# MLP2 in eighths of its hidden columns, with seven block products in every other chunk of the up-projection

**Profile.** How to read it: one execution, slowest core, us unless ns; L and a number is a source line. 1 busy time by engine, 2 the same in 40 slices (tenths; PEclk the granted TensorE clock), 3 DMA queues, 4 the chain that set the end, 5 groups by cost and what they waited for, 6 DMA issues and landing times.

```text
span 2082.8 us, 23150 instructions
## 1 busy us (share of the span) xinstructions
PE 2025.4 (97%) x8897; PEld 1642.6 (79%) x8897; DVE 1283.4 (62%) x1314; ACT 1038.0 (50%) x1369; POOL 112.6 (5%) x215
## 2 busy tenths in 40 slices
PE   3999989999999999999999999999999999999998
PEld 1777568888888888887788888888888888888887
DVE  7989877657665555556556656655555555554555
ACT  3333535445444444554666755555444544544544
POOL 0000012001101100100100100000000000000000
PEclk9999999999999999999999999999999999999999
DMA  9999998868776656765556555566666666656663
GB/s 399 411 385 376 337 363 268 291 229 282 265 240 192 217 196 193 221 209 165 178 176 210 171 187 171 183 186 205 226 191 186 239 201 185 232 201 190 208 217 120
DMA packets 225782, 484.39 MB, mean 233 GB/s; under 512 B 17648, under 2 KB 32432, under 8 KB 216848
## 3 DMA queue, kind: packets, MB, share of 16 engines
q1 hardware_dynamic: 217552, 469.56, 66.2%
q0 software_dynamic: 6960, 9.97, 1.7%
q10 hardware_dynamic: 1168, 3.46, 0.4%
HBM read 459.84 MB, written 2.10 MB: 222 GB/s over the span
## 4 chain that ended last, share of the span: by engine, by line
PE 86%; DVE 6%; DMA 6%; ACT 2%; issue 0%; ACTq 0%; DVEq 0%
PE ps L545 27%; PE ps L547 27%; PE ps L546 27%; DVE scr L1422 2%; DMA raw<-in_w_mod 2%; DMA raw<-in_fnet_w 2%; DVE w_low L1410 2%; DMA raw<-in_w_mlp_in 1%; DVE scr L1437 1%; PE ps L600 1%; ACT w_high L987 1%; PE ps L617 1%; PE ps L641 0%; PE ps L613 0%; DMA qk_moved<-in_g_out_fox 0%
## 5 line engine op out<-in xcount | busy, mean ns | idle before, releaser
L1410 DVE TENSOR_TENSOR w_low<-raw,w_high 128x1024 fp32r<-128x1024 f32 x672 | 818.3, 1222 | 674.1 <-ACT w_high L987 673.6
L987 ACT ACTIVATE w_high<-raw 128x1024 fp32r<-128x1024 f32 x672 | 707.6, 1059 | 869.6 <-PE ps L547 765.2
L545 PE MATMUL ps<-w_high,h_both 128*128 128x512 f32 x1536 | 606.7, 395 | 8.2 <-DVE w_low L1410 6.5
L547 PE MATMUL ps<-w_high,h_both 128*128 128x512 f32 x1536 | 599.6, 390 | 0.0
L546 PE MATMUL ps<-w_low,h_both 128*128 128x512 f32 x1536 | 599.6, 390 | 0.0
L545 PE MATMUL ps<-w_high,u_high 128*128 128x512 f32 x1152 | 449.3, 390 | 0.7 <-DVE u_low L1897 0.7
L547 PE MATMUL ps<-w_high,u_low 128*128 128x512 f32 x1152 | 448.3, 389 | 0.0
L546 PE MATMUL ps<-w_low,u_high 128*128 128x512 f32 x1152 | 448.2, 389 | 0.0
L545 PEld LDWEIGHTS ps<-w_high,h_both 128*128 128x128 f32 x1536 | 289.7, 189 | 73.1 <-DVE w_low L1410 7.6
L547 PEld LDWEIGHTS ps<-w_high,h_both 128*128 128x128 f32 x1536 | 289.4, 188 | 61.1
L546 PEld LDWEIGHTS ps<-w_low,h_both 128*128 128x128 f32 x1536 | 289.6, 189 | 60.4 <-issue 1.7
(11 more groups left out here) (194 smaller groups left out, 894.6 us busy)
## 6 DMA issues: line engine op xcount, KB each, us to landing
raw<-in_w_mod SPq DMA_DIRECT2D x96, 1024.0 KB, 7.1
raw<-in_w_mlp_in SPq DMA_DIRECT2D x64, 1024.0 KB, 5.7
raw<-in_w_mlp_out SPq DMA_DIRECT2D x64, 1024.0 KB, 5.2
raw<-in_w_up SPq DMA_DIRECT2D x64, 1024.0 KB, 5.5
raw<-in_w_down SPq DMA_DIRECT2D x64, 1024.0 KB, 5.2
raw<-in_w_in SPq DMA_DIRECT2D x48, 1024.0 KB, 5.1
raw<-in_fnet_w SPq DMA_DIRECT2D x16, 1024.0 KB, 6.9
raw<-in_w_out SPq DMA_DIRECT2D x16, 1024.0 KB, 5.1
```

The lines of the kernel that those rows point to most:

```text
L545: eng.matmul(dst, ah, wh, start=(k == 0), stop=False)
L547: last = eng.matmul(dst, al, wh, start=False, stop=(k == KT - 1))
L987: eng.activation(w_high[:, h % LEAD, :], raw[:, slot, (h % 2) * 2 * CW:(h % 2 + 1) * 2 * CW], ACT.Copy).then_inc(high_ready, 1)
L1410: eng.tensor_tensor(w_low[:, h % LEAD, :], raw[:, slot, piece], w_high[:, h % LEAD, :].bitcast(f32), ALU.subtract).then_inc(raw_used if h ...
```

**Timings so far.**

| what | value |
|---|---|
| time before, median of 3 runs | 2084.88 us (2083.01 to 2087.32) |
| the profiled execution's own time | 2084.62 us |
| span of the profiled execution | 2082.8 us |
| TensorE busy (matmul) | 2025.4 us, 97% |
| VectorE busy | 1283.4 us, 62% |
| ScalarE busy | 1038.0 us, 50% |
| GpSimd busy | 112.6 us, 5% |
| DMA moved | 484.39 MB, mean 233 GB/s |

**Computes.**

```python
        h2 = rmsnorm(x, g_mlp[l])
        u = jax.nn.relu(jnp.einsum('bsd,df->bsf', h2, w_up[l]))
        x = x + jnp.einsum('bsf,fd->bsd', u * u, w_down[l])
    return rmsnorm(x, g_final)
```

**Modification.** MLP2 is cut into eight units of 1024 hidden columns. The first two go up as before; from then on unit e goes up (24 slots) and then unit e-1 goes down (16 slots), and the last unit goes down at the end. In the up-projection of units 2 to 7 every chunk holds 2 x 2 weight blocks (two row blocks, two column blocks), and the chunks alternate. One kind makes the eight block products as before. The other makes seven, Strassen's, with sums of weight blocks that VectorE computes into `grow` (three instructions for a chunk, one chunk ahead), sums of token tiles made once (`combos`), and eight additions for a unit (`combine`) that put the products together from all eight PSUM banks. A chunk of this kind has seven blocks to split, in four slots of 2, 2, 2 and 1 blocks. The exchange of the hidden blocks of units 2 to 7 is issued by GpSimd in place of SyncE. ScalarE no longer squares `xs` after every down-projection, only after the last.

```diff
+SEVEN, EIGHT, DOWN = range(3)
+PAIRS = HALVES // 2
+FAST_UP = [(kind, part) for _ in range(PAIRS) for kind, parts in ((SEVEN, 4), (EIGHT, 2)) for part in range(parts)]
+FAST_DOWN = [(DOWN, part) for _ in range(2 * NC) for part in range(2)]
+UNIT, DOWN_SLOTS = len(FAST_UP), len(FAST_DOWN)
+STEP = UNIT + DOWN_SLOTS
+FAST_SLOTS = 2 * (FAST_UP + FAST_DOWN)
+SLOTS_ALL = len(FAST_SLOTS)
+DOWN_BANKS = (4, 6, 0, 2)
+DOWN_ADDS = {4 * c + 3: c for c in range(NC)}
+FIRST_SLOTS = 4 * HALVES + DOWN_SLOTS
+SUMS_AT = [6 * k - 2 for k in range(PAIRS)]
+COMBOS_AT = 24
+COPY_AT = UNIT - 6
+COMBINE_AT = {UNIT - 4: 0, UNIT - 2: 1, UNIT - 1: 2}
+RELU_AT = {UNIT - 1: 0, UNIT + 1: 1}
+TURN_AT = {UNIT: 0, UNIT + 7: 1}
+TAKE_AT = {UNIT + 6: 0, UNIT + 13: 1}
+GAIN_AT = {5: 0, 9: 1}
...
+            def up_chunk(e, m):
+                load(w_up[bass.ds(2 * m * P, 2 * P), bass.ds(e * 2 * CW, 2 * CW)]
+                     .rearrange("(k p) n -> p k n", p=P), 2)
+            def down_chunks(e):
+                for c in range(NC):
+                    for j in range(2):
+                        chunk(w_down, e * 2 * CW + j * 4 * P, c * CW)
+            for ch in range(4 * NC):
+                mlp_chunk(w_up, w_down, 0, ch)
                 exchange_behind(ch)
+            for ch in range(2 * NC):
+                c, j = divmod(ch, 2)
+                chunk(w_down, j * 4 * P, c * CW)
+                exchange_behind(4 * NC + ch)
+            with t.loop(eng, 1, QUARTERS, raw=32) as q:
+                for part in range(2):
+                    for m in range(HALVES):
+                        up_chunk(2 * q + part, m)
+                    down_chunks(2 * q + part - 1)
+            down_chunks(2 * QUARTERS - 1)
...
+            for n in range((QUARTERS - 1) * NC):
+                if n == (QUARTERS - 1) * NC - 2:
+                    eng.wait_ge(combined, (QUARTERS - 1) * 16)
+                    eng.dma_start(grow[:, :], g_final.broadcast_to([P, D])).then_inc(grow_in, 16)
+                eng.wait_ge(t_blocks, (QUARTERS + 1) * NC + n + 1)
+                for a in range(QUADS):
+                    for q in range(QUADS):
+                        eng.dma_start(exchanged[q * BLOCK:(q + 1) * BLOCK, a * RUN:(a + 1) * RUN],
...
+            def weight_part(last):
+                slot = t.c["half"] % LEAD
+                if last:
+                    t.add("raw")
+                    eng.wait_ge(raw_used, t.used())
+                else:
+                    t.add("chunk")
+                    eng.wait_ge(low_first, t.c["chunk"])
+                t.add("half")
+                return slot
+            def three(bank, a_high, a_low, slot, block, start, stop):
+                wh, wl = (part[:, slot, block * CW:(block + 1) * CW] for part in (w_high, w_low))
+                dst = ps[:, bank, :]
+                eng.matmul(dst, a_high, wh, start=start, stop=False)
+                eng.matmul(dst, a_high, wl, start=False, stop=False)
+                return eng.matmul(dst, a_low, wh, start=False, stop=stop)
...
+            def seven_products(k, before):
+                first, last = k == 0, k == PAIRS - 1
+                sums = [(combos[:, 0, n, k, :], combos[:, 1, n, k, :]) for n in range(4)]
+                k1, k2 = 4 * k, 4 * k + 1
+                slot = weight_part(False)
+                before(0)
+                three(4, *token_tile(k1, 0), slot, 0, first, last)
+                three(0, *token_tile(k2, 0), slot, 1, first, False).then_inc(half_used, 1)
+                slot = weight_part(False)
+                three(5, *sums[0], slot, 0, first, last)
+                three(7, *sums[2], slot, 1, first, last).then_inc(half_used, 1)
+                slot = weight_part(False)
+                before(1)
+                three(6, *sums[1], slot, 0, first, last)
+                three(1, *token_tile(k2, 1), slot, 1, first, False).then_inc(half_used, 1)
+                slot = weight_part(True)
+                before(2)
+                three(2, *sums[3], slot, 0, first, False).then_inc(half_used, 1)
+            def eight_products(k, before):
+                last = k == PAIRS - 1
+                for n in range(2):
+                    slot = weight_part(n == 1)
+                    if n:
+                        before(3)
+                    for tt in range(TT):
+                        for kk in range(2):
+                            ins = three(2 * n + tt, *token_tile(4 * k + 2 + kk, tt), slot, kk,
+                                        k == 0 and n == tt == 1 and kk == 0, last and kk == 1)
+                    ins.then_inc(half_used, 1)
+            def fast_up():
+                def before(n):
+                    if n in (0, 2):
+                        eng.wait_ge(summed, t.c["summed"] - (n == 0))
+                for k in range(PAIRS):
+                    seven_products(k, before if k == 0 else lambda n: None)
+                    eight_products(k, before if k == 0 else lambda n: None)
+                t.add("combined", 8)
+            def fast_down(e, end=False):
+                first = HALVES * (e % 2)
+                span = (u_high, u_low)
+                for c in range(NC):
+                    bank = DOWN_BANKS[c]
+                    if end:
+                        eng.wait_ge(summed, t.c["summed"] + c + 1 - NC)
+                    elif e == 0:
+                        eng.wait_ge(up_taken, t.c["up"])
+                    else:
+                        eng.wait_ge(combined, t.c["combined"] - (4, 4, 2, 0)[c])
+                    slots = []
+                    for h in range(4):
+                        hh = first // 2 + h
+                        if c == 0 and h % 2 == 0:
+                            eng.wait_ge(t_low, t.c["t"] + h + TT)
...
-                mlp(end=q == QUARTERS - 1, turn_end=q == 0)
+            mlp(turn_end=True, count=4 * HALVES)
+            fast_down(0)
+            eng.wait_ge(combos_low, 1)
+            for e in range(2, 2 * QUARTERS):
+                fast_up()
+                fast_down(e - 1)
+            fast_down(2 * QUARTERS - 1, end=True)
...
+            def fast_high(kind, part):
+                h = t.c["high"]
+                slot = t.c["raw"] % RAW
+                if part == 0:
+                    eng.wait_ge(raw_loaded[slot], t.arrived())
+                eng.wait_ge(half_used, t.at("high", 1 - LEAD))
+                if kind == SEVEN and part in (1, 2):
+                    eng.wait_ge(sums_ready, t.at("sums", 2 * part - 1))
+                    source = weight_sums(2 * part - 2, 2 * part)
+                else:
+                    source = raw_blocks(slot, kind, part)
+                eng.activation(ring(w_high, h % LEAD, 1 if part == 3 else 2), source, ACT.Copy).then_inc(high_ready, 1)
+                t.add("high")
+                if kind == SEVEN and part == 2:
+                    t.add("sums", 3)
+                if part == (3 if kind == SEVEN else 1):
+                    t.add("raw")
...
+            def copy_first(i):
+                eng.wait_ge(half_used, t.at("done", i + 1))
+                eng.wait_ge(t_blocks, t.at("up", 0))
+                eng.activation(hidden[:, 0, :], ps[:, 4, :], ACT.Copy).then_inc(first_copied, 1)
+                t.add("copied")
+            def relu_square(c):
+                t.add("up")
+                here = (hidden, hidden_odd)[c % 2]
+                t.add("combined", 6 if c % 2 == 0 else 2)
+                eng.wait_ge(combined, t.at("combined", 0))
+                for tt in range(TT):
+                    last = eng.activation(here[:, tt, :], here[:, tt, :], ACT.Relu, scale=rstd[:, tt:tt + 1])
+                last.then_inc(up_taken, 1)
+                eng.wait_ge(up_taken, t.at("up", 0))
+                eng.activation(here, here, ACT.Square).then_inc(up_ready, 1)
...
+            def fast_body(behind):
+                slots = FAST_SLOTS + behind
+                for i in range(SLOTS_ALL):
+                    fast_high(*slots[i + LEAD])
+                    step, j = divmod(i, STEP)
+                    if j == COPY_AT:
+                        copy_first(i)
+                    if j in RELU_AT:
+                        relu_square(2 * step + RELU_AT[j])
+                    if j in TAKE_AT:
+                        take_exchanged(2 * step + TAKE_AT[j], t.at("pool_moved", 0), pool=True)
...
-            with t.loop(eng, 0, QUARTERS - 1, high=64, raw=32, moved=MOVED, done=64, up=NC, summed=NC,
-                        squared=TT * NC):
-                mlp_body(xs, scaled=True)
-            mlp_body(xs, scaled=True, end=True)
+            first_eighths()
+            with t.loop(eng, 1, QUARTERS - 1, high=SLOTS_ALL, raw=32, pool_moved=4 * SHARE, done=SLOTS_ALL, up=NC,
+                        summed=2 * NC, sums=6 * PAIRS, combined=16, copied=2):
+                fast_body(FAST_SLOTS)
+            fast_body(FAST_DOWN)
...
+            def fast_low(kind, part):
+                h = t.c["low"]
+                slot = t.c["raw"] % RAW
```

(255 more changed lines are left out.)

5 lines of the change are left out of this document (2 added, 3 removed).

**After the run.** The kernel needs nearly the same time, 0.35% more.

| | median us | ratio to the kernel before, 95% interval |
|---|---|---|
| before (20 runs) | 2081.9 | |
| changed (20 runs) | 2088.65 | 1.0035 [1.0027, 1.0043] |

A forecast was written before the change was run, and what follows sets the result against it. The prediction took MLP2 to be bound by TensorE alone, with slack on VectorE and ScalarE. It summed 2084.9 - 16.3 + 16.8 + 2.5 to about 2087 us, no change, range 2075 to 2100.

The forecast's parts named there:

- The saving, 16.3 us: MLP2, seven-product chunks of six units: 72 matmuls removed at 0.227 us each, all on the path, 16.3 us saved.
- the exchange issued by GpSimd and the combining additions: MLP2: the combining additions and the exchanges should fit behind the down-projection's slots; no time was added for them.
- 18 waits: MLP2, before eight-product chunks: TensorE waits about 0.75 us, 1.3 in a unit's first pair; 16.8 us over six units.
- the one with 0.5 us more for each wait: Strongest way to slower, in MLP2: each of the 18 waits 0.5 us longer, 2096 us; slower as a whole 0.40.
- the one with half of the waits gone: Way to faster, in MLP2: the chain overlaps more and half the waits vanish, 2079 us; faster by over 0.2% 0.24.
- The first down-projection, forecast as 2.5 us: First down-projection of MLP2: it waits for the last group's relu behind one more split, once about 2.5 us.
- The sum, forecast as 2087 us and "no change": Whole kernel: 2084.9 - 16.3 + 16.8 + 2.5 given as about 2087 us; within 0.2% 0.36.
- The rival that VectorE is too full: MLP2, rival posed in the follow-ups: VectorE has too much to do, so moving sums stays within 3 us; no chance given.

**Why the prediction was right, and which terms were small.**

The main cause: the change saves 72 matmuls, 16.3 us (72 x 0.2266), and the three weight sums stand in VectorE's order just ahead of the low part that TensorE needs next, which makes TensorE wait 18 times and loses about 17.8 us. At the first down-projection 4.2 us more are lost in the profiled execution. With the same sums placed two slots later in VectorE's order, and the wait at the first down-projection cut to the PSUM banks that each group needs, the kernel takes 2064.74 us against 2082.13 before, ratio 0.992: the whole saving appears.

- **The saving, 16.3 us.** Right, and shown: with the sums two slots later and that wait cut, no wait of TensorE is left, and MLP2 takes 16.4 us less from its first matmul to its last than in the kernel before (680.7 us against 697.0 in the profiled executions); the whole kernel takes 0.8% less, 16.7 us. So units of 1024 columns, the exchange issued by GpSimd and the combining additions cost TensorE nothing, as forecast.
- **18 waits, forecast as 0.75 us, and 1.3 us in the first pair of a unit**, because the three sums and the low part behind them take longer than the 21 matmuls that cover them. Right in place, number and size, and so in mechanism. The starts of the matmuls in the timeline showed 0.70 us of delay and 0.11 us at the restart, 0.81 together (1.27 in the first pair); in the last two units 0.07 us more each, for which no cause was found. Sum: 4 x (1.27 + 0.81 + 0.81) + 2 x (1.34 + 0.88 + 0.88) = 17.8 us against 16.8 forecast. The part left out is the restart: after a wait the second matmul started 0.34 us after the first in place of 0.227. The waits averaged 0.99 us against 0.93 forecast, so neither rival came, the one with 0.5 us more for each wait and the one with half of the waits gone.
- **The first down-projection, forecast as 2.5 us.** The wait was right (2.46 us of delay and 0.11 at the restart). Not foreseen: right after it the granted clock was at 0.5, the 1.2 GHz level, for some 3.3 us of the profiled execution, and the whole place cost 4.2 us (thirteen matmul spacings took 7.14 us in place of 13 x 0.2266 = 2.95). With that wait alone taken away, matmuls ran on at 2.4 GHz, and the kernel took 3.1 us less (2085.59 against 2088.65). That the wait brought the fall is not shown: with the sums one slot later the same wait stood in the trace, and the clock did not fall.
- **The sum, forecast as 2087 us and "no change".** The forecast's own terms, -16.3 + 16.8 + 2.5, make +3.0, so 2087.9 and not 2087. By the trace it is -16.3 + 17.8 + 4.2 = +5.7 us of the 6.3 by which the spans differ; the other 0.6 is spread over matmul spacings a little above those of the kernel before. The two terms of loss were each sized a little small, 1.0 and 1.7 us, and that is why the point of the forecast said "no change", while its chances put slower first (0.40 against 0.36). The measured 2088.65 us lies only 1.7 above 2087, and some of that nearness is luck: the forecast started from 2084.9 us, of three runs, where the 20 runs behind the result have 2081.9. Against those the step is +7.3 us, and its interval (+0.27% to +0.43%) is clear of the bound of 0.2%.
- **The rival that VectorE is too full.** It falls. In the changed kernel VectorE was busy for 9.07 of the 11.03 us of a chunk pair, and TensorE waited; in the run with the sums two slots later VectorE had the same work and TensorE never waited. Moved by one slot only, the sums still cost 5.5 us in 18 waits, because the low part ahead of them had to wait for a ring slot.

On reading such gaps the Trainium skill says, in Perfetto Trace Analysis, Optimization Strategy, to find the semaphore that blocks and make that dependency start sooner. The trace agrees: with the low parts put ahead of the sums the 18 gaps were gone. The same section of the Trainium skill says that the same gap repeating for a stretch can mean too few buffers. Here 18 gaps of two sizes went with no buffer added, by order alone.

On the clock, the Trainium skill (TensorE: Matmul & The Clock Gate, What's actually happening) has two states, 1.2 GHz after idleness and 2.4 GHz under activity. The traces show both levels. The same section of the Trainium skill says that the point of the switch, at a kernel's start, varies from run to run. The traces show the like: from 50 to 70 us, far ahead of the change, the mean granted clock was 0.91 in the profiled execution of the kernel before, 0.83 in the changed kernel's and 1.00 in that with the sums two slots later. At the first down-projection it differed whether the clock fell at all. After the same 2.3 us wait it fell to 0.5 in the changed kernel's profiled execution, and stayed at 1.00 in that of the kernel with the sums one slot later.

**What to carry to other kernels.**

When matmuls are traded for work on another engine, don't compare busy shares: write down, for each slot that TensorE needs, what stands ahead of it in the other engine's order since the last buffer came free, and compare that chain with the matmuls that cover it. Work that is needed later belongs behind the work that is needed next: moving three instructions by two slots turned +0.35% into -0.8%, together with one wait narrowed to the banks it protects (by itself worth 3 to 4 us). Include in the chain when each buffer of the ring comes free; that was missing in the estimate for the move by one slot, which came out 6 us short.

**What the runs showed of the hardware.**

- After a wait of 2.3 us the granted clock was at the 1.2 GHz level for about 3.3 us in one execution (matmuls 0.43 us apart in place of 0.227) and at 1.00 in an execution of another of the kernels; through the stretch with the 18 waits of up to 1.1 us it was 1.00.
- After each of the 18 waits the second matmul started 0.34 us after the first in place of 0.227: a restart cost 0.11 us beyond the wait itself.
- Sums that depend on one another through a semaphore started 1.26 and 0.73 us apart (1526.76, 1528.02, 1528.75 in the changed kernel). VectorE instructions that did not wait for the one before them started 1.14 and 0.61 us after one of the same two sizes. The wait for one's own result cost 0.12 us each time.
